# A two-layer transformer kernel: the third token tile ranked between the gate steps, loop loads begun inside the gates, dense products three panels behind the fetched rows

## The chip, the cores and the metric

One core of one Trainium2 chip runs the whole program in one launch. The metric is the device time of one execution in microseconds; lower is better. The engines of the core are named as the profile names them: PE is TensorE (PEld its weight loads), DVE is VectorE, ACT is ScalarE, POOL is GpSimd, SP is SyncE, which here only issues DMAs.

## The reference, cut to what matters

Two transformer blocks run over 512 tokens of width 1024. The change lies in the feed-forward layer at the end of the first block, a layer of product-key experts:

```python
x = x + merged @ w_out
x = x + peer_layer(rms_norm(x, norm_ffn_g), w_peer_q, peer_keys, peer_u, peer_v)
```

There are 16384 experts, numbered by a pair of keys (128 x 128). For every token and each of 8 heads the layer takes the 16 best of each of two key lists, forms the sums of pairs, keeps the 16 best pairs and turns them into gates with a softmax. So every token has 128 picks. Expert e has a row u[e] and a row v[e], each of 1024 floats; the token gets the sum over its picks of gate * gelu(x . u[e]) * v[e].

## The kernel before, in words

The layer stands in the block from line 1238 to line 1800, which all engines enter together. The 512 tokens are four tiles of 128. Two kinds of work are done at the same time:

- Tiles 0 and 1 (256 tokens, ND = 2) go **dense**. For each of 128 panels of 128 experts, `hidden` (lines 1758 to 1766) multiplies a panel of u (0.52 MB, three buffers `ud`) with the tokens, ScalarE's `panel` (1688) applies Gelu and parks the result in one of 17 places (`park`, NPK = 17). VectorE's `weigh_panel` (1607) multiplies it with the gates of that panel, and `outputs` (1768) multiplies it with a panel of v (0.52 MB, three buffers `vd`).
- Tiles 2 and 3 go by **fetched rows**. For each of their 256 picks GpSimd fetches 128 rows of u and 128 rows of v by an indirect DMA (0.52 MB each, eight buffers each). VectorE's `dot` (1614) takes the row products, ScalarE the Gelu, `weigh` (1626) the gates, `add_row` (1634) adds the row of v.

Ahead of that stands the making of the gates for the dense tiles. `rank` (1447) finds a tile's 16 best pairs per head, `finish` (1492) the softmax and the expert numbers, and `expert_rows` (1481) the row numbers of a fetched tile. The order before is ORD = 2, 0, 1: tile 2 first, so that its first rows can be fetched early; tile 3 is ranked in pieces inside the loop (`rank_last`, 1540, a generator of 23 pieces). Then 64 gate steps (1529 to 1538 on VectorE) build for four tokens each two sets of one-hot rows, which TensorE multiplies (line 1835) into a 128 x 128 table of gates per token. ScalarE makes every fourth of the column sets (1711 to 1718) and copies the result to a staging buffer (1728), of which there are two, each for eight steps. SyncE stores each full one (2.1 MB, eight stores, line 1380) to a DRAM tensor `gates` and later loads it back with the axes turned, 1 MB for eight panels at a time (`gj`, line 1388). Nine panels of u are parked ahead of the gate steps (NPK_A) and eight between them (NPK_B), two eighths of a panel after every second step.

The memory of the stages overlaps: the buffers `vd`, `gj`, the last two row buffers of u (`ulate`) and four of v (`vlate`) lie over the staging buffers and one-hot sets. So SyncE waits for all eight stores (lines 1381, 1382) before it loads anything of the loop, and GpSimd (1415 to 1417) before its seventh row of u. Six rows of u and four of v are fetched before that.

In the loop the order is written out by hand. For group g of 0 to 129 (lines 1656 to 1669) VectorE does `weigh_panel(g + 1)`, then in turn two `add_row` of group g - 2 and two `dot` of group g, then `weigh(g - 1)` and one piece of tile 3's ranking. SyncE for panel j (1383 to 1393) loads gates every eighth panel, then v of panel j when the products of panel j - 3 are done, then u of panel j + 17. At the end the four tiles are turned back by TensorE (`turn_out`, 1784) and added to x (`add`, 1646) in the order 2, 0, 1, 3.

Of the kernel before, what the change touches and what calls it, by code (L numbers as in the profile page):

```python
# [26 lines left out]
P = 128  # L27
T = 512
NT = T // P
# [48 lines left out]
def program(nc, io):  # L78
# [1159 lines left out]
    with ExitStack() as st:  # L1238
        NU, U_EARLY = 8, 6
        LAG = 2  # L1240
        G = 2
# [5 lines left out]
        NPK_A, NPK_B = 9, 8  # L1247
# [3 lines left out]
        BETWEEN, PART = NSTEP // NPK_B, 2  # L1251
        ORD = list(range(ND, ND + 1)) + list(range(ND)) + list(range(ND + 1, NT))
# [16 lines left out]
        for n, w in (("far", 2 * 2 * HEADS * TOPK * TOPK), ("idf", 2 * HEADS * 2 * TOPK), ("rest", HEADS * NCAND), ("cand", HEADS * NCAND),  # L1269
                     ("best", HEADS * TOPK), ("pos", HEADS * TOPK), ("posh", 2 * HEADS * TOPK), ("posx", 4 * HEADS * TOPK),  # L1270
                     ("posf", 2 * 2 * HEADS * TOPK), ("ptile", 2 * 2 * NPICK)):
# [12 lines left out]
        w_late = at - x0  # L1284
        size["ada_w"] = (size["urow"][0], (U_EARLY + 2) * D)
# [4 lines left out]
        def cut(name, dt=F32):  # L1290
# [13 lines left out]
        v_slot += [cut("vlate")[:, k * D:(k + 1) * D] for k in range(4)]  # L1304
# [10 lines left out]
        ptile = cut("ptile").rearrange("p (x a n) -> p x a n", x=2, a=2)  # L1315
# [5 lines left out]
        gj = cut("gj").rearrange("p (r s c t) -> p r s c t", r=2, s=NST, c=GB)  # L1321
# [4 lines left out]
        LATE_EXP = 20  # L1326
# [21 lines left out]
                 "off colhot_act c_zero c_act ada_rows ada_copied ada_columns")  # L1348
# [12 lines left out]
        def _(sp):  # L1361
# [4 lines left out]

            for g in range(6):
# [8 lines left out]
            for s in range(NST):  # L1376
                for j in range(NPK_A + RJ + s * NPK_B // NST, min(NPK, NPK_A + RJ + (s + 1) * NPK_B // NST)):
                    load_u(j)
                sp.wait_ge(S["copied"], (s + 1) * PER)
                sp.dma_start(gates_m[s], stage[:, s % 2]).then_inc(stored[s % 2], 16)  # L1380
            for b in range(2):
                sp.wait_ge(stored[b], 16 * NST // 2)
            for j in range(EXP_N):
                if j % GB == 0:
                    b = j // GB
                    if b >= 2:
                        sp.wait_ge(S["w"], (b - 1) * GB)
                    sp.dma_start(gj[:, b % 2], gates_m[:, :, j:j + GB].rearrange("s r c t -> r s (c t)")).then_inc(gj_landed[b % 2], 16)
                if j >= RJ:
                    sp.wait_ge(S["out"], j - RJ + 1)  # L1390
                sp.dma_start(vd[:, j % RJ], io["v"][j]).then_inc(vd_landed[j % RJ], 16)
# [9 lines left out]
        def _(pool):  # L1401
# [8 lines left out]
            def fetch_u(n):  # L1410
# [18 lines left out]
            for x in range(NT - 2):  # L1429
                pool.wait_ge(S["places"], x + 1)  # L1430
                pool.wait_ge(S["cand"], x + 2)
# [1019 lines left out]
```

## Time and profile before

| what | value |
|---|---|
| median of three timed runs | 2273.97 us (2273.53 to 2280.85) |
| the profiled execution, its own time | 2270.7 us |
| its span from the first to the last instruction | 2268.7 us |
| TensorE busy, share of the span | 85% |
| VectorE busy | 67% |
| GpSimd / ScalarE busy | 37% / 23% |
| mean of the DMA engines over the span | 286 GB/s |
| this layer: from its first instruction to the next stage's | 624.3 to 1830.5 us |
| the gate steps, first instruction to last store issued | 704.6 to 804.8 us |
| the expert loop, first dot to last addition | 818.0 to 1825.9 us |

All later times are microseconds from the start of the span. A timeline row gives start, length, engine, line, operation, what it writes and reads, how many instructions are merged (x), and in brackets how long the engine stood idle before it and who ended that. A row of the windows gives a stretch and its length, then for each engine the busy time and count, then the granted TensorE clock (1.00 is 2.4 GHz, 0.50 is 1.2 GHz), the share of the DMA engines' time and the GB/s that they moved.

### The profile page before, as it was taken

What the parts mean: (1) busy time and instruction counts of PE and PEld (TensorE: products, weight loads), DVE (VectorE), ACT (ScalarE), POOL (GpSimd) and SP (SyncE); (2) the same over time, 40 slices, a digit from 0 to 9 for tenths busy, and PEclk for the clock granted to TensorE, in tenths of its full rate; (3) what the DMA queues carried; (4) which work ended last, traced back from release to release, by engine and by line L of the source; (5) the groups of instructions that cost most, each with busy time, mean ns of one, the idle gap of its engine ahead of it and who ended that gap; (6) DMA issues with size and microseconds to landing.
All of it is one profiled execution on the core that took longest, in us unless ns stands there. A gap on an engine that the chain in (4) does not pass through costs nothing. (4 is left out here: it accounts for less than half of the span.)

```text
span 2268.7 us, 24638 instructions
## 1 busy us (share of the span) xinstructions
PE 1933.6 (85%) x8290; PEld 1326.6 (58%) x8290; DVE 1517.4 (67%) x3147; ACT 519.0 (23%) x1206; POOL 849.2 (37%) x638
## 2 busy tenths in 40 slices
PE   5997789959887979988899889888896659998987
PEld 3874568748656856655555555555552237754555
DVE  5468745468987966776666666666667778436654
ACT  3344122122135820010000000000000032336541
POOL 3430034333231044555555454555556613320002
PEclk8998589979979989999999999999998979999989
DMA  7987979676485589999999999999999932201002
GB/s 282 356 324 255 315 279 388 222 293 232 158 301 193 207 340 405 406 406 406 406 406 407 408 406 406 405 406 406 406 406 403 389 116 90 75 19 38 1 1 74
DMA packets 187404, 648.95 MB, mean 286 GB/s; under 512 B 19601, under 2 KB 36113, under 8 KB 186001
## 3 DMA queue, kind: packets, MB, share of 16 engines
q1 hardware_dynamic: 101888, 336.45, 39.0%
q0 software_dynamic: 73728, 268.47, 29.9%
q10 hardware_dynamic: 11664, 42.47, 5.4%
q8 instruction: 67, 1.10, 0.2%
q14 instruction: 57, 0.46, 0.1%
HBM read 561.33 MB, written 85.98 MB: 285 GB/s over the span
## 5 line engine op out<-in xcount | busy, mean ns | idle before, releaser
L1775 PE MATMUL ps<-arena 128*128 128x512 f32 x1024 | 499.1, 633 | 132.3 <-DVE arena L1612 112.8
L1623 DVE CUSTOM_DVE_ANT_0 arena<-arena 128x1024 bf16<-128x1024 f32 x256 | 313.8, 1226 | 279.4 <-DMA arena<-u_rows,u_row 162.9
L1764 PE MATMUL ps<-rows_n,arena 128*128 128x256 f32 x2048 | 468.7, 380 | 0.6 <-DMA arena<-in_u 0.6
L1764 PEld LDWEIGHTS ps<-rows_n,arena 128*128 128x128 f32 x2048 | 387.5, 191 | 100.0 <-issue 53.3
L1775 PEld LDWEIGHTS ps<-arena 128*128 128x128 f32 x1024 | 197.3, 200 | 379.8 <-issue 220.7
L1406 POOL DMA_INDIRECT arena<-u_rows,u_row x256 | 293.5, 1146 | 202.7 <-DMA gates<-arena 122.4
L1406 POOL DMA_INDIRECT arena<-in_v,expert x192 | 201.5, 1049 | 314.0 <-DVE arena L1644 296.0
L1644 DVE SCALAR_TENSOR_TENSOR arena<-arena,wt 128x1024 f32<-128x1024 f32 x192 | 245.7, 1280 | 0.4
L1739 ACT ACTIVATE ge<-dots 128x2 f32<-128x2 f32 x128 | 26.2, 205 | 903.7 <-DVE dots L1623 903.7
L192 DVE STREAM_TRANSPOSE tdst<-tsrc 128x1024 f32<-128x1024 f32 x128 | 155.3, 1230 | 86.8 <-DMA tsrc<-in_u 40.8
L237 POOL TENSOR_TENSOR in_wlo<-in_raw,in_whi 128x1024 fp32r<-128x1024 f32 x45 | 114.2, 2539 | 226.6 <-ACT in_whi L233 226.6
L237 POOL TENSOR_TENSOR mg_wlo<-mg_raw,mg_whi 128x1024 fp32r<-128x1024 f32 x32 | 79.7, 2492 | 239.5 <-ACT mg_whi L233 239.5
L488 PE MATMUL ps<-act_hi,in_whi 128*128 128x512 f32 x360 | 97.2, 414 | 32.0 <-PEq L258 16.0
L488 PEld LDWEIGHTS ps<-act_hi,in_whi 128*128 128x128 f32 x360 | 68.9, 196 | 50.9 <-issue 35.6
L237 POOL TENSOR_TENSOR o_wlo<-o_raw,o_whi 128x1024 fp32r<-128x1024 f32 x8 | 21.2, 2644 | 201.0 <-ACT o_whi L233 201.0
L488 PE MATMUL ps<-act_lo,in_whi 128*128 128x512 f32 x360 | 92.0, 398 | 0.0
L488 PE MATMUL ps<-act_hi,in_wlo 128*128 128x512 f32 x360 | 90.1, 392 | 0.0
L1406 POOL DMA_INDIRECT rows_n<-in_v,expert x64 | 67.5, 1055 | 57.6 <-DVE arena L1644 47.7
L233 ACT ACTIVATE in_whi<-in_raw 128x1024 fp32r<-128x1024 f32 x45 | 47.6, 1060 | 176.3 <-PE ps L488 175.8
L1612 DVE TENSOR_TENSOR arena<-arena 128x256 f32<-128x256 f32 x128 | 53.5, 419 | 39.6 <-DMA arena<-gates 39.2
L1644 DVE SCALAR_TENSOR_TENSOR arena<-rows_n,wt,arena 128x1024 f32<-128x1024 f32 x62 | 79.3, 1280 | 0.0
L488 PEld LDWEIGHTS ps<-act_lo,in_whi 128*128 128x128 f32 x360 | 69.2, 192 | 16.1
(444 smaller groups left out, 2780.9 us busy)
## 6 DMA issues: line engine op xcount, KB each, us to landing
tsrc<-in_u SPq DMA_DIRECT2D x128, 512.0 KB, 7.7
u_rows<-tdst SPq DMA_DIRECT2D x128, 512.0 KB, 6.3
arena<-in_u SPq DMA_DIRECT2D x128, 512.0 KB, 7.6
arena<-in_v SPq DMA_DIRECT2D x128, 512.0 KB, 7.6
in_raw<-in_panels ACTq DMA_DIRECT2D x37, 512.0 KB, 3.7
gates<-arena SPq DMA_DIRECT2D x8, 2048.0 KB, 8.7
arena<-gates SPq DMA_DIRECT2D x16, 1024.0 KB, 18.6
mg_raw<-in_panels ACTq DMA_DIRECT2D x28, 512.0 KB, 6.7
```

The lines of the kernel that those rows point to most:

```text
L192: nc.vector.transpose(tdst[:, x % NDST].rearrange("p (x l) -> p x l", l=32), blocks[:, :, b]).then_inc(self.turned, 1)
L233: nc.scalar.activation(self.hi[:, i % 2], self.raw[:, i % RING], ACT.Copy).then_inc(self.hi_ready, 1)
L237: nc.gpsimd.tensor_tensor(self.lo[:, i % 2], self.raw[:, i % RING], self.hi[:, i % 2].bitcast(F32), ALU.subtract).then_inc(self.lo_ready, 1)
L488: mm = nc.tensor.matmul(bank, w[:, i % 2, k - ks[0] + s.get("w0", 0)], a[:, k], start=x == 0 and k == ks[0], stop=x == 2 and k == ks[-1])
L1406: nc.gpsimd.indirect_dma_start(out=dst, out_offset=None, in_=table, in_offset=bass.IndirectOffsetOnAxis(ap=rows[:, t, k:k + 1], axis=0)).t ...
L1612: nc.vector.tensor_tensor(w, w, gj[:, b % 2, :, j % GB], ALU.mult).then_inc(S["w"], 1)
L1623: nc.vector.tensor_tensor_reduce(out=junk[:, n % 2], in0=u_slot[n % NU], in1=hrows[:, n // NPICK], scale=1.0, scalar=0.0, op0=ALU.mult, op ...
L1644: nc.vector.scalar_tensor_tensor(out=out, in0=row, scalar=by, in1=out, op0=ALU.mult, op1=ALU.add).then_inc(S["pv"], 1)
L1739: nc.scalar.activation(ge[:, j % 2], dots[:, j % 2], ACT.Gelu).then_inc(S["gelu"], 1)
L1764: mm = nc.tensor.matmul(ps[:, j % 2, 0:TD], ud[:, j % RJ, k], rows_n2[:, 0, k], start=k == 0, stop=k == KD - 1)
L1775: mm = nc.tensor.matmul(ps[:, 4 + 2 * t + c], park[:, j % NPK, t * P:(t + 1) * P], vd[:, j % RJ, c * T:(c + 1) * T], start=j == 0, stop=j ...
```

## The change

- VectorE ranks tiles 0 and 1 first, in their natural order (ORD is gone). Tile 2 is ranked by the generator that before served tile 3 alone (now `rank_pieces(t)`): six pieces stand between `finish(0)` and `finish(1)`, two more before the copies of the turned indices, and the other fifteen after every even gate step up to step 28. The last piece gives the row numbers of tile 2, so GpSimd's first ten rows come after it.
- Six panels are parked ahead of the gate steps and eleven between them; TensorE's parts are spread evenly over the steps.
- The buffers are laid out anew: the three `vd` and the first late row buffer lie over the first staging buffer only, `gj1` over the one-hot sets, `gj0` and `vlast` over neither.
- Before the last store SyncE waits for the stores of the first staging buffer, loads the first three panels of v and 7/8 of the first gates; the last eighth is copied by ScalarE from the staging buffer (`late_gates`). GpSimd fetches the seventh row of u after the stores of the first buffer, and the fifth row of v after all stores. Later loads of gates are issued four panels earlier.
- In the loop `weigh_panel` runs LEAD = 3 groups later against dots and rows.
- At the end tiles 2 and 3 are turned and added before tiles 0 and 1.

```diff
+        LEAD = 3
-        NPK_A, NPK_B = 9, 8
+        NPK_A, NPK_B = 6, 11
-        BETWEEN, PART = NSTEP // NPK_B, 2
-        ORD = list(range(ND, ND + 1)) + list(range(ND)) + list(range(ND + 1, NT))
+        parked_by = lambda n: n * NPK_B * KD // NSTEP
...
-        for n, w in (("vd", RJ * D), ("gj", 2 * GB * TD), ("ulate", (NU - U_EARLY) * D), ("vlate", 4 * D)):
+        for n, w in (("vd", RJ * D), ("ulate", (NU - U_EARLY) * D), ("vlate", 3 * D), ("gj1", GB * TD), ("gj0", GB * TD), ("vlast", D)):
...
+            def load_v(j):
+                if j >= RJ:
+                    sp.wait_ge(S["out"], j - RJ + 1)
+                sp.dma_start(vd[:, j % RJ], io["v"][j]).then_inc(vd_landed[j % RJ], 16)
+
+            def load_gates(b, n):
+                sp.dma_start(gj[b % 2][:, 0:n], gates_m[0:n, :, b * GB:(b + 1) * GB].rearrange("s r c t -> r s c t")).then_inc(gj_landed[b % 2], 16)
...
             for s in range(NST):
                 for j in range(NPK_A + RJ + s * NPK_B // NST, min(NPK, NPK_A + RJ + (s + 1) * NPK_B // NST)):
                     load_u(j)
+                if s == NST - 1:
+                    sp.wait_ge(stored[0], 16 * NST // 2)
+                    for j in range(RJ):
+                        load_v(j)
+                    sp.wait_ge(stored[1], 16 * (NST // 2 - 1))
+                    load_gates(0, s)
                 sp.wait_ge(S["copied"], (s + 1) * PER)
                 sp.dma_start(gates_m[s], stage[:, s % 2]).then_inc(stored[s % 2], 16)
-            for b in range(2):
-                sp.wait_ge(stored[b], 16 * NST // 2)
             for j in range(EXP_N):
-                if j % GB == 0:
+                b = j // GB + 1
+                if j % GB == GB // 2 and b * GB < EXP_N:
+                    if b == 1:
+                        sp.wait_ge(S["built"], NSTEP)
+                        sp.wait_ge(stored[1], 16 * NST // 2)
+                    else:
                         sp.wait_ge(S["w"], (b - 1) * GB)
+                    load_gates(b, NST)
...
                 if n == U_EARLY:
-                    for b in range(2):
-                        pool.wait_ge(stored[b], 16 * NST // 2)
+                    pool.wait_ge(stored[0], 16 * NST // 2)
...
+                if n == 4:
+                    pool.wait_ge(S["late_gates"], 1)
+                    pool.wait_ge(stored[1], 16 * NST // 2)
...
-            for x in range(NT - 1):
-                rank(x)
-                if x:
-                    finish(x - 1)
-            finish(NT - 2)
+            rank(0)
+            rank(1)
+            finish(0)
+            third = rank_pieces(ND)
+            for x in range(6):
+                next(third)
+            finish(1)
...
+            for x in range(2):
+                next(third)
             v.wait_ge(S["turned"], 1)
...
                 ins.then_inc(S["colhot"], 1)
+                if n % 2 == 0:
+                    next(third, None)
...
                 v.wait_ge(gj_landed[b % 2], 16 * (b // 2 + 1))
+                if j == 0:
+                    v.wait_ge(S["late_gates"], 1)
...
-            weigh_panel(0)
             for g in range(EXP_N + 2):
-                if g + 1 < EXP_N:
-                    weigh_panel(g + 1)
+                if g + 1 >= LEAD:
+                    weigh_panel(g + 1 - LEAD)
...
+                if g == 2:
+                    gate_exp(0)
                 if g >= 2:
                     panel(g - 2)
-                if g == 2:
-                    gate_exp(0)
             gate_exp(1)
...
-                if n % BETWEEN == 0 and n:
-                    panel(NPK_A + n // BETWEEN - 1)
-            panel(NPK - 1)
+                while parked_by(n) >= (parked + 1) * KD:
+                    panel(NPK_A + parked)
+                    parked += 1
+                if n == THIRD_EXP:
+                    gate_exp(ND)
+            act.wait_ge(S["copied"], NSTEP)
+            nc.scalar.activation(gj[0][:, NST - 1], stage[:, (NST - 1) % 2, 0:GB], ACT.Copy).then_inc(S["late_gates"], 1)
+            for p in range(parked, NPK_B):
+                panel(NPK_A + p)
...
-                if j + NPK < EXP_N:
-                    panel(j + NPK)
+                if j >= LEAD and j - LEAD + NPK < EXP_N:
+                    panel(j - LEAD + NPK)
...
-                t = (ND, 0, 1, ND + 1)[x]
+                t = (ND, ND + 1, 0, 1)[x]
...
-                if n % PART == PART - 1:
-                    k = KD // (BETWEEN // PART) * (n % BETWEEN // PART)
-                    hidden(NPK_A + n // BETWEEN, range(k, k + KD // (BETWEEN // PART)))
+                for c in range(parked_by(n), parked_by(n + 1)):
+                    hidden(NPK_A + c // KD, [c % KD])
```

## Rows read from the trace of the kernel before

**Rows 1.** The page, bytes moved in 40 equal slices of the span.

```profile
GB/s 282 356 324 255 315 279 388 222 293 232 158 301 193 207 340 405 406 406 406 406 406 407 408 406 406 405 406 406 406 406 403 389 116 90 75 19 38 1 1 74
```

**Rows 2.** Windows: last gate steps, loop's start, loop; last columns clock, DMA share, GB/s.

```profile
750.00:800.00 50.00, 47.57 (x333) 42.87 (x333) 47.24 (x132) 44.95 (x103) 0.00 (x0) 1.00 0.54 212
...
800.00:805.00 5.00, 4.80 (x32) 4.00 (x32) 2.84 (x8) 3.85 (x8) 0.00 (x0) 1.00 0.01 3
805.00:810.00 5.00, 0.00 (x0) 0.00 (x0) 0.00 (x0) 0.39 (x1) 0.00 (x0) 0.80 0.97 410
810.00:815.00 5.00, 0.00 (x0) 0.00 (x0) 0.00 (x0) 0.00 (x0) 2.62 (x3) 0.50 0.52 147
...
1100.00:1700.00 600.00, 536.86 (x1775) 334.98 (x1774) 390.48 (x594) 35.37 (x148) 315.25 (x295) 0.98 1.03 406
```

**Rows 3.** Timeline of SyncE's and GpSimd's issues; then landing of the gates' eight stores.

```profile
745.08 0.43 SPq L1380 DMA_DIRECT2D gates<-arena  x1
...
804.77 0.32 SPq L1380 DMA_DIRECT2D gates<-arena  x1
...
811.77 0.93 POOL L1406 DMA_INDIRECT arena<-u_rows,u_row  x1 [122.37 <-DMA gates<-arena]
...
DMA to landing us min/median/max: 6.3/8.7/10.1
```

**Rows 4.** Timeline of VectorE ahead of the gate steps.

```profile
652.05 0.29 DVE L1474 TENSOR_SCALAR arena<-arena 128x256 f32<-128x256 f32 x1
658.36 0.29 DVE L1497 TENSOR_REDUCE gsum<-gate 128x8 f32<-128x128 f32 x1 [6.01 <-ACT gate L1686]
...
663.63 0.29 DVE L1483 SCALAR_TENSOR_TENSOR expert<-arena 128x128 uint32<-128x128 f32 x1
...
665.02 0.29 DVE L1450 CAST arena<-idx 128x256 f32<-128x256 uint32 x1
...
672.45 1.51 DVE L1175 MAX8 arena<-arena 128x8 f32<-128x112 f32 x8
...
683.66 0.29 DVE L1497 TENSOR_REDUCE gsum<-gate 128x8 f32<-128x128 f32 x1
...
703.35 0.42 DVE L1525 COPY i1T<-ps 128x256 f32<-128x256 f32 x1 [1.14 <-PE ps L1781]
...
704.60 0.69 DVE L1533 TENSOR_TENSOR arena<-cf,i1T 128x512 f32<-128x512 f32 x1
```

**Rows 5.** Timeline of ScalarE, the second of the gates' Exps.

```profile
677.14 0.31 ACT L1686 ACTIVATE gate<-gate 128x128 f32<-128x128 f32 x1
```

**Rows 6.** Timeline of VectorE in the gate steps, one step and the next one's start.

```profile
730.48 0.69 DVE L1533 TENSOR_TENSOR arena<-cf,i1T 128x512 f32<-128x512 f32 x1
731.09 0.86 DVE L1537 TENSOR_SCALAR arena<-cf,i2T,gT 128x128 f32<-128x128 f32 x3
731.86 0.68 DVE L1533 TENSOR_TENSOR arena<-cf,i1T 128x512 f32<-128x512 f32 x1
```

**Rows 7.** Timeline of TensorE in the gate steps: two panel parts, two steps, two parts.

```profile
709.36 1.03 PE L1764 MATMUL ps<-rows_n,arena 128*128 128x256 f32 x4
710.23 2.13 PE L1835 MATMUL ps<-arena 128*128 128x128 f32 x16
712.20 1.03 PE L1764 MATMUL ps<-rows_n,arena 128*128 128x256 f32 x4
```

**Rows 8.** Timeline of VectorE in the loop, one piece of tile 3's ranking.

```profile
938.71 0.71 DVE L1592 TENSOR_TENSOR arena<-cb,arena 128x512 f32<-128x512 f32 x1
939.45 0.69 DVE L1595 TENSOR_REDUCE cb<-arena 128x32 f32<-128x512 f32 x1
```

**Rows 9.** Timeline of the loop's end: last awaited row, last panel, last dot, additions.

```profile
1803.89 1.30 DVE L1623 CUSTOM_DVE_ANT_0 arena<-arena 128x1024 bf16<-128x1024 f32 x1 [1.18 <-DMA arena<-u_rows,u_row]
...
1810.75 3.70 PE L1775 MATMUL ps<-arena 128*128 128x512 f32 x8 [1.39 <-DVE arena L1612]
...
1819.11 1.23 DVE L1623 CUSTOM_DVE_ANT_0 arena<-arena 128x1024 bf16<-128x1024 f32 x1
...
1825.90 3.76 DVE L1651 TENSOR_TENSOR xT<-ps,xT 128x512 f32<-128x512 f32 x6
```

More of the change, by code:

```diff
@@ L1284, in program @@
         w_late = at - x0
+        half_stage = EXP_N * TS
+        assert size["ulate"][0] + D == size["stage"][0] + half_stage and size["gj1"][0] == size["rowm"][0]
+        assert size["gj0"][0] == size["colm"][0] + size["colm"][1]
         size["ada_w"] = (size["urow"][0], (U_EARLY + 2) * D)
@@ L1303, in program @@
         v_slot += [cut("vrow")[:, k * D:(k + 1) * D] for k in range(2)]
-        v_slot += [cut("vlate")[:, k * D:(k + 1) * D] for k in range(4)]
+        v_slot += [cut("vlate")[:, k * D:(k + 1) * D] for k in range(3)] + [cut("vlast")]
         NV = len(v_slot)
@@ L1427, in fetch_v @@
                 fetch(v_slot[n % NV], v_rows, expert, n, v_landed[n % NV])
-            for x in range(NT - 2):
+            for x in range(ND):
                 pool.wait_ge(S["places"], x + 1)
-                pool.wait_ge(S["cand"], x + 2)
+                if x == 0:
+                    pool.wait_ge(S["cand"], 2)
                 for a in range(2):
@@ L1474, in rank @@
                 nc.vector.tensor_scalar(posf[:, x % 2], posf[:, x % 2], STRIDE, None, ALU.mult).then_inc(S["places"], 1)
-                v.wait_ge(S["places"], x + 1)
-                if x == NT - 2:
-                    for a in range(2):
-                        ins = distances(nc.vector, x, a)
-                    step(ins)
             def expert_rows(t, tile):
@@ L1605, in rank_last @@
                 expert_rows(t, l_tile)
+            rank(0)
[5 more added lines that the diff above has]
+            finish(1)
+            a, b = VEC["ada_b"][0], VEC["norm_g_2"][0]
+            v.wait_ge(S["ada_columns"], 6)
+            step(nc.vector.scalar_tensor_tensor(out=mod[:], in0=ps[:, 7, 0:24], scalar=float(P), in1=vecs[:, a:a + 24],
+                                                op0=ALU.mult, op1=ALU.add))
+            step(nc.vector.tensor_scalar(gain2[:], mod[:, 8:16], 1.0, None, ALU.add))
+            nc.vector.tensor_tensor(gain2[:], gain2[:], vecs[:, b:b + KD], ALU.mult)
+            for x in range(2):
+                next(third)
+            v.wait_ge(S["turned"], 1)
+            for a, dst in enumerate((i1T, i2T, gT)):
+                nc.vector.tensor_copy(dst[:], ps[:, 4 + a, 0:TD])
+            nc.vector.tensor_scalar(less_gT[:], ps[:, 6, TB - 1:TD:TB], -1.0, None, ALU.mult).then_inc(S["copied_t"], 1)
+            v.wait_ge(S["copied_t"], 1)
+            iota = cst("iota")
+            for n in range(NSTEP):
+                if n >= 2:
+                    v.wait_ge(S["built"], n - 1)
+                s = slice(n * TB, (n + 1) * TB)
+                nc.vector.tensor_tensor(rowm[:, n % 2], iota.unsqueeze(1).broadcast_to([P, TB, EXP_N]),
+                                        i1T[:, s].unsqueeze(2).broadcast_to([P, TB, EXP_N]), ALU.is_equal).then_inc(S["rowhot"], 1)
+                for x in range(TB - 1):
+                    c = n * TB + x
+                    ins = nc.vector.tensor_scalar(colm[:, n % 2, x], iota, i2T[:, c:c + 1], gT[:, c:c + 1], ALU.is_equal, ALU.mult)
+                ins.then_inc(S["colhot"], 1)
+                if n % 2 == 0:
+                    next(third, None)
             def weigh_panel(j):
@@ L1722, in _ @@
             last_column(1)
+            parked = 0
             for n in range(NSTEP):
@@ L1825, in _ @@
             turn(1, lambda t: turn_in[:, 1, t])
-            pe.wait_ge(S["gates"], ND + 1)
+            pe.wait_ge(S["gates"], ND)
             turn(2, lambda t: gate[:, t].rearrange("p h k -> p (h k)")).then_inc(S["turned"], 1)
```

73 lines of the change are left out of this document (19 added, 54 removed).

## The prediction

> **What bounds the kernel now.** I read the slices of the page first. From slice 15 to slice 30 the bytes moved stand flat near 406 GB/s [rows 1]: this is the expert loop, and one window over 600 us of it gives 406 GB/s with the DMA engines' share above 1 [rows 2]. Ahead of it, slices 10 to 14 move only 158 to 340 GB/s. So the loop ends when its bytes are through, and the change can gain in two ways only: the full rate must begin earlier, or the path behind the last bytes must become shorter. The total of bytes stays (but for 0.13 MB), so each MB moved before the point at which the full rate begins is worth 1 / 0.4055 = 2.47 us.
>
> The windows around the loop's start [rows 2] show what there is to win. From 800 to 805 us nothing moves (3 GB/s), from 805 to 810 the last store of the gates does, from 810 to 815 there is a hole (147 GB/s). The queue rows say why: the store is issued at 804.77, and GpSimd stands 122.37 us until 811.77 for the stores to land [rows 3]; SyncE stands for the same landing. 5 x 0.003 + 5 x 0.410 + 5 x 0.147 = 2.80 MB pass between 800 and 815, where 6.1 MB could.
>
> **Part 1: the third tile leaves the front of the gates.** VectorE's rows ahead of the gates [rows 4] run in one chain: rank, rank, finish (which first idles 6.01 us for an Exp), rank of the third tile from 665.02 with its own two subtractions up to 683.66, finish twice with a second wait for an Exp between, copies, and the first gate step at 704.60.
> The new chain, with the same durations: the first two ranks end at 652.34 as before. The Exp of the first tile now stands ahead of the Gelu panel on ScalarE, so it is ready. Finish takes 658.36 to 663.63 plus 0.29 less overlap, 5.3 us, so 657.6. Six pieces of the third tile follow (two conversions, candidates, first search, half of the replacement). In the trace the same work up to the second search takes 665.02 to 672.45 plus 1.51 = 8.9 us; two pieces (half a replacement, an estimated 1.0, and the search of 1.51) come later, so six are 6.4 us: 664.0. Now VectorE must wait: the second Exp ends at 677.14 + 0.31 = 677.45 [rows 5], behind TensorE's row products and panel 3, which this change does not move. So the six pieces cost nothing, with 13.4 us of idle as their cover; without it they would cost 6.4. GpSimd's subtractions for the second tile begin at 652.3 and have 25 us; on VectorE the pair took under 5. Then finish (682.75), the three small steps (0.6), two pieces (2.5), 685.9. TensorE's turns end near 684.7 and are hidden. The copies and the first step: 704.60 - 703.35 = 1.25, so the gates begin at 687.15 instead of 704.60, **17.45 us earlier**. The three panels that leave this front (9 parked becomes 6) were hidden behind VectorE and give nothing.
>
> **Part 2: the gate steps get longer.** Before, five stores stand between 745.08 and 804.77 [rows 3], eight steps apart: 59.69 / 40 = 1.49 us per step. VectorE needs 1.38 for one from start to start, 0.69 and 0.86 less their overlap, up to 1.45 without any; say 1.41 [rows 6]. TensorE needs 0.985 for the four gate products (712.20 - 710.23 for two steps) and 0.435 for one of the panel's eight parts (710.23 - 709.36 for two) [rows 7]. Eight panels over 64 steps are one part per step, 1.42; eleven are 1.375 parts, **1.58**.
> VectorE gets 15 more pieces, one after each even step up to step 28. Eight of them are a subtraction and a reduction, 938.71 to 939.45 plus 0.69 and a gap, 1.45 each, 11.6 [rows 8]. The others: the third tile's whole rank and finish cost 18.64 + 6.66 = 25.3 us in one go [rows 4], of which 9.0 are the large subtractions and reductions; of the 16.3 left, 8.9 are spent ahead of the gates, so about 7. Sum 18.6. For 30 steps VectorE is the slower: 30 x 1.41 + 18.6 = 60.9 us (2.03 per step, TensorE has 0.45 of slack). For 34 more TensorE is: 34 x 1.60 (0.02 for jitter) = 54.4. With 1.5 us for TensorE's part of step 29 the gates end at 687.15 + 60.9 + 1.5 + 54.4 = 803.95, and the last store is issued near 803.8 (TensorE's last panel parts and ScalarE's last copy run beside each other); before it is issued at 804.77. So of 17.45 us **only about 1 is left**. Bounds: jitter as before (1.49 against 1.42, 5%) costs 2 us more, none at all gives back 0.7.
>
> **Part 3: the loop's first loads begin inside the gates.** Of the stores, the fastest lands 6.3 us after its issue, the median 8.7 [rows 3]. The last store would be issued at 803.8, the one before it eight TensorE steps earlier, at 791.0, with nothing beside it, so it lands at 797.3. Then SyncE issues three value panels (1.57 MB) and 7/8 of the first gates (0.92 MB), GpSimd one row (0.52 MB); at 803.8 comes the last store (2.1 MB) and right behind it three panels of u (1.57 MB). These 6.7 MB keep the engines full from about 799.7 (1.1 us to the first byte and 1.3 lost in the ramp, as the hole of before shows) to 816; the last store lands by 812 and the rows follow. By 815 the change has moved 15.3 x 0.4055 = 6.20 MB where before moved 2.80. 3.40 MB are 8.4 us; with the 0.13 MB that are copied on ScalarE and never read back, **8.7 us**. This holds the 1 us of part 2 in it: a gate stage that ends later takes it away one for one. VectorE's new wait for the first gates stands behind four dots now, not ahead of them; the wait on the landing of a row near 826 stops VectorE, but the queues are filled by then.
> The bound below: if the loads of a kilobyte per run are slow or the ramp repeats, 3 us less, 5.7. Above: the median landing is not met by a faster one, so no more than 1 us on top.
>
> **Part 4: rows three panels ahead.** At equal bytes three value panels less have been loaded, 1.57 MB, so a given row lands 3.9 us earlier; VectorE's last wait for a row is at 1803.89, from there on it runs through [rows 9]. But the end grows. Before: last dot starts 1819.11, ends 1820.3; the last additions end at 1825.90 + 3.76 = 1829.66, **9.3 us** behind it. After: behind the last dot come two more panel weights (2 x 0.4), so the last panel is weighed at +3.6; TensorE does the last two panels back to back from +0.5, 2 x 3.70, to +7.9; then ScalarE's copies and three tiles turned and added one after the other (1.1 to turn the first, 3 x 1.25 to add): **+12.7**. So +3.4 - 3.9 = **-0.5 us**. Bounds: nothing of the 3.9 (VectorE had been the limit anyhow), +3.4; nothing of the growth, -3.9.
>
> **Sum.** -8.7 - 0.5 = -9.2. The third tile's ten early rows (5.2 MB) now fall into the gates' steps 29 to 37 beside a store; if that store lands late, ScalarE waits for its buffer. 5.2 + 2.1 + 0.5 MB take 19 us at the full rate, against 12.8 us of eight steps plus the 4 us head start of the rows: 0 to 2 us, I take 0.5. Sum **-8.7**, rounded to -9. The profiled execution took 2270.7 (span 2268.7); the median of the three timed runs is 2273.97, 3.3 higher. 2273.97 - 9 = **2265**.
>
> **Rivals.**
> A, the tail is paid in full: the last rows before were taken at VectorE's own pace, so nothing lands usefully earlier. Then -8.7 (loads) + 3.4 (tail) + 0.5 (late store) = -4.8, and with the jitter of before -2.8: **2270**. For it: from 1803.89 on there is no idle on VectorE. Against: at 1803.89 there still was one. 0.25.
> B, slower, TensorE's clock falls among the interleaved steps. There TensorE has gaps of about 0.45 us per step that it lacks now. At the half rate (1.2 of 2.4 GHz) a step costs 3.17, over VectorE's 2.03; in all 30 steps +34 us, so -9 + 34 = +25, **2299**. It decides from 8 steps at the half rate on. For it: after a stand of some us the clock falls (the window 810 to 815 shows 0.50 [rows 2]). Against: the stretch 750 to 800 ran at granted 1.00 with TensorE busy 47.57 of 50 us, and the loop's 600 us at 0.98 with 536.86 [rows 2].
> This is where the Trainium skill speaks against the change: "TensorE: Matmul & The Clock Gate", section "A second HAM failure mode", says that frequent short idles between groups of matmuls can make the clock swing between its two levels. By that rule B would be the likely case; the trace so far shows falls only behind long stands. 0.06.
> C, the change does not do what it says: the loads ahead of the loop only queue behind each other, the gates end 2 to 4 us late by jitter and the late store, and the tail is even. -9 + 4 + 3 = -2, **2272**. 0.12.
> My forecast: 0.57.
>
> **How the numbers follow.** About 0.3%, 6.8 us, is what a measurement of this kernel can tell from no change; faster means under 2267.2. The forecast's own spread, 2259 to 2269, is on that side with some 0.52 of its 0.57; A adds 0.08. Faster 0.60, same 0.32, slower 0.08 (B, and what C may miss). Below, the bounds of the parts add up to -9.2 - 3.4 (no growth of the tail) - 1 (landing) - 0.7 (no jitter) = -14.3, 2259.7; above stand A and C, 2272. On either side I add the 3.3 that lie between the profiled execution and the median: 2256 to 2275.
>
> **What would show it.** Right: the first gate step near 687; the step at 2.0 us for 30 steps and 1.6 behind; the last store near 804; GB/s over 380 from 800 on without a hole; the end of the last dot to the end of the additions 12 to 13 us. Wrong: gates that end after 808 (part 2), a second hole before 815 (part 3), a granted clock under 0.9 in the first half of the gates (B), or a last row that is taken no earlier, counted from the loop's full rate, than before (A).

## The result and the profile after

The changed kernel takes 2271.44 us (median of 20 runs, 2265.72 to 2275.67), the kernel before on the same chip 2277.85 (20 runs). The ratio is 0.9978, 95% interval 0.9967 to 0.9988: **5.0 us faster** (2.7 to 7.5), where 9 were forecast. That is inside the 0.3% that were called no change; the time itself lies inside the stated 2256 to 2275. (The two medians are 6.4 apart; all comparisons below go by the ratio.) The profiled execution took 2269.39 us, its span is 2267.5.

The page's slices after [rows 1]:

```profile
GB/s 268 367 324 255 307 279 386 231 298 218 172 287 122 302 376 405 407 408 406 406 405 406 406 406 407 407 406 406 406 405 403 345 115 89 75 19 38 1 1 74
```

A slice is 56.7 us long, and the flat stretch begins with slice 15 in both kernels; the gain shows only in the bytes ahead of it: slices 13 and 14 have 302 and 376 for 207 and 340, slice 12 has 122 for 193. The windows of the changed kernel [rows 2] (busy time of TensorE, its weight loads, VectorE, ScalarE and GpSimd, then granted clock, DMA share, GB/s):

```profile
750.00:800.00 50.00, 49.95 (x351) 45.35 (x351) 46.77 (x131) 44.71 (x103) 11.15 (x10) 1.00 0.84 326
800.00:805.00 5.00, 3.42 (x24) 2.89 (x22) 5.00 (x11) 2.91 (x8) 0.00 (x0) 1.00 1.02 384
805.00:810.00 5.00, 0.98 (x1) 0.50 (x2) 2.14 (x6) 0.20 (x1) 0.00 (x0) 0.68 1.03 377
810.00:815.00 5.00, 4.97 (x8) 1.83 (x6) 4.96 (x10) 0.20 (x1) 0.91 (x1) 0.64 0.97 401
...
1100.00:1700.00 600.00, 533.86 (x1769) 334.16 (x1769) 387.73 (x591) 35.52 (x148) 308.97 (x293) 0.98 1.03 406
```

The hole between 800 and 815 is gone (384, 377 and 401 GB/s for 3, 410 and 147), and the loop runs at the same 406 GB/s. The queues say why, SyncE's and GpSimd's issues in the changed kernel [rows 3]:

```profile
797.29 1.28 SPq L1372 DMA_DIRECT2D arena<-in_v  x3
798.61 0.43 SPq L1375 DMA_DIRECT2D arena<-gates  x1
803.22 0.34 SPq L1396 DMA_DIRECT2D gates<-arena  x1
...
797.53 0.94 POOL L1422 DMA_INDIRECT arena<-u_rows,u_row  x1 [34.88 <-DMA gates<-arena]
```

Three value panels and the first gates are queued 5.9 and 4.6 us ahead of the last store, and so is GpSimd's first row behind its wait (5.7 us). VectorE ahead of the gates [rows 4]:

```profile
654.95 3.43 DVE L1512 TENSOR_TENSOR gate<-gate,gsum 128x128 f32<-128x128 f32 x1
...
679.66 0.29 DVE L1510 TENSOR_REDUCE gsum<-gate 128x8 f32<-128x128 f32 x1 [10.57 <-ACT gate L1700]
...
689.21 0.69 DVE L1611 TENSOR_TENSOR arena<-cf,i1T 128x512 f32<-128x512 f32 x1
...
749.00 0.68 DVE L1611 TENSOR_TENSOR arena<-cf,i1T 128x512 f32<-128x512 f32 x1
```

These times need one correction: work that the change doesn't touch puts the layer's begin at another time in each execution. It is VectorE's first conversion, at 624.33 in the profile of before and at 626.58 here:

```profile
626.58 0.42 DVE L1469 CAST arena<-idx 128x256 f32<-128x256 uint32 x1 [0.78 <-PEq L1226]
```

So the gates begin 2.25 less than 689.21 shows, at 686.96 on the clock of before. All comparisons of places below are counted from the layer's begin. What the transfers have done is the sum over the layer's first 1100 us, from the DMA view of 624.33 to 1724.33 (before) and of 626.58 to 1726.58 (changed):

```profile
DMA packets 121274, 413.66 MB, mean 376 GB/s; under 512 B 11967, under 2 KB 27327, under 8 KB 120190
```

```profile
DMA packets 122225, 417.46 MB, mean 380 GB/s; under 512 B 12087, under 2 KB 27319, under 8 KB 121141
```

3.80 MB more, at 0.406 MB per us **9.4 us of lead**. At the other end of the loop [rows 9] the changed kernel's timeline shows:

```profile
1799.30 1.23 DVE L1638 CUSTOM_DVE_ANT_0 arena<-arena 128x1024 bf16<-128x1024 f32 x1 [1.31 <-DMA arena<-u_rows,u_row]
...
1805.65 1.23 DVE L1638 CUSTOM_DVE_ANT_0 arena<-arena 128x1024 bf16<-128x1024 f32 x1 [0.94 <-DMA arena<-u_rows,u_row]
...
1811.82 1.23 DVE L1638 CUSTOM_DVE_ANT_0 arena<-arena 128x1024 bf16<-128x1024 f32 x1 [0.15 <-DMA arena<-u_rows,u_row]
...
1813.52 8.83 PE L1796 MATMUL ps<-arena 128*128 128x512 f32 x16 [2.48 <-DVE arena L1627]
...
1822.39 2.07 ACT L1768 ACTIVATE arena<-ps 128x512 f32<-128x512 f32 x4 [9.09 <-PE ps L1796]
...
1824.72 2.48 DVE L1666 TENSOR_TENSOR xT<-ps,xT 128x512 f32<-128x512 f32 x4 [0.17 <-PE ps L1817]
```

The last dot product ends at 1813.05, 1186.5 us into the layer for 1196.0 before: 9.5 earlier, which is the lead and nothing more. The last addition ends at 1827.20, so **14.15 us** follow the last dot product, for 9.32 before: 4.8 more. -9.5 + 4.8 = -4.7 in this execution, next to the 5.0 of the runs. That the two agree so closely is partly luck: a second profile of the same kernel, below, has half the lead.

### The profile page after: what moved, and what is told of

It is laid out like the page before. It is cut to its first block and busy times, and to the rows that moved or that the text cites. A ratio compares the mean times of both kernels' runs of the same rounds, so it can differ in the third digit from the quotient of the medians.

```text
span 2267.5 us, 24661 instructions
## 1 busy us (share of the span) xinstructions
PE 1933.9 (85%) x8290; PEld 1321.3 (58%) x8290; DVE 1522.9 (67%) x3159; ACT 517.4 (23%) x1206; POOL 844.5 (37%) x638
## 5 line engine op out<-in xcount | busy, mean ns | idle before, releaser
L1785 PE MATMUL ps<-rows_n,arena 128*128 128x256 f32 x2048 | 474.4, 381 | 0.9 <-DMA arena<-in_u 0.9
L1796 PEld LDWEIGHTS ps<-arena 128*128 128x128 f32 x1024 | 197.1, 201 | 388.2 <-issue 215.5
L1856 PE MATMUL ps<-arena 128*128 128x128 f32 x512 | 70.8, 282 | 15.3 <-DVE arena L1615 9.0
L1856 PEld LDWEIGHTS ps<-arena 128*128 128x128 f32 x512 | 65.9, 194 | 26.4 <-DVE arena L1611 19.1
```

The source lines that it names most:

```text
L1785: mm = nc.tensor.matmul(ps[:, j % 2, 0:TD], ud[:, j % RJ, k], rows_n2[:, 0, k], start=k == 0, stop=k == KD - 1)
L1796: mm = nc.tensor.matmul(ps[:, 4 + 2 * t + c], park[:, j % NPK, t * P:(t + 1) * P], vd[:, j % RJ, c * T:(c + 1) * T], start=j == 0, stop=j ...
L1856: mm = nc.tensor.matmul(ps[:, 2 + n % 2, x * P:(x + 1) * P], rowm[:, n % 2, x], colm[:, n % 2, x], start=True, stop=True)
```

## Experiments

The theory: early loads and the third tile's place give a lead in bytes, which the last dot product follows one for one; the lag and the order of the last turns bring the last row no earlier and are paid behind the last dot product. The main rival: the transfers set the end whatever the dense products do, so a lag that is given back gains nothing. All runs stand against the kernel before on the same chip; ratios are turned into us with its 2276 us.

**The lag given back before the end.**

```diff
-                if g + 1 >= LEAD:
-                    weigh_panel(g + 1 - LEAD)
+                goal = min(EXP_N, g + 2 - LEAD + sum(g >= c for c in (112, 116, 120)))
+                while weighed < goal:
+                    weigh_panel(weighed)
+                    weighed += 1
...
-                t = (ND, ND + 1, 0, 1)[x]
+                t = (ND, 0, 1, ND + 1)[x]
```

Here and below the order of the turns is changed in `add` and `turn_out` alike; one of the two lines is shown.

> The changed kernel, with the lag of three panels given back before the loop ends: one more panel is weighed in each of groups 112, 116 and 120, and the last part is turned last again, as before the change. Theory (the early loads gained 9.3 us of bytes, and the lag costs it back behind the last dot product): the last panel is weighed beside the last rows, the stretch behind the last dot product falls from 14.2 us to about 9 or 10, and the time is about 3.5 us under the changed kernel, 8 us under the kernel before. Rival (the transfers set the end, and panels that are moved forward only push rows back by as much): the last dot product ends about 4 us later, what is behind it shrinks by as much, and the time is that of the changed kernel within 1 us.

Measured: 0.9968 (0.9957 to 0.9978), 7.3 us under the kernel before, 2.3 under the changed one. The last dot product stays 7.6 us early with a lead of 8.5, and what follows it is 9.34 us. So the lag's price can be taken back without losing the lead; the rival falls in the profile, while the intervals of the times still overlap.

**A lag of one, with the new order of turns.**

```diff
-        LEAD = 3
+        LEAD = 1
...
-                if g + 1 >= LEAD:
+                if LEAD <= g + 1 < LEAD + EXP_N:
```

> The changed kernel with the dense products one panel behind the place that they had before, instead of three. Theory (the lag costs its panels at the end and brings nothing elsewhere): two of three panels' dense work leave the stretch behind the last dot product, which falls from 14.2 us to about 11, and the time is 2 to 3.5 us under the changed kernel. Rival one (transfers set the end): within 1 us of it. Rival two (the lag is what lets the early loads keep their lead at the loop's start, since fetched rows need no panel ahead of them): the lead of 9.3 us is smaller by 2 us or more in the windows behind the gates, and the time is that of the changed kernel or above.

Measured: 0.9975 (0.9963 to 0.9986), 0.7 us under the changed kernel, where 2 to 3.5 were expected; by the time alone rival one could stand. The profile speaks against it. The lead is 10.3 us, the last dot product 10.2 early: rival two falls, the lag isn't what keeps the lead. But 12.42 us follow, not 11. TensorE in this kernel:

```profile
1808.25 3.70 PE L1796 MATMUL ps<-arena 128*128 128x512 f32 x8 [1.39 <-DVE arena L1627]
1819.46 5.38 PE L1817 MATMUL ps<-cf,arena 128*128 128x128 f32 x24 [7.52 <-DVE arena L1659]
```

The last panel's products end at 1811.95, ahead of the last dot product's end (1813.75). Then TensorE stands 7.5 us for VectorE's last row sums, since the fourth tile is now turned second, and the turns of the first two tiles queue behind it. This is a cost that my theory had not seen; the last run of this section tests it.

**The early loads moved behind the last store.**

```diff
-                if s == NST - 1:
-                    sp.wait_ge(stored[0], 16 * NST // 2)
-                    for j in range(RJ):
-                        load_v(j)
-                    sp.wait_ge(stored[1], 16 * (NST // 2 - 1))
-                    load_gates(0, s)
...
+            for b in range(2):
+                sp.wait_ge(stored[b], 16 * NST // 2)
+            load_gates(0, NST - 1)
+            for j in range(RJ):
+                load_v(j)
...
-                    pool.wait_ge(stored[0], 16 * NST // 2)
+                    for b in range(2):
+                        pool.wait_ge(stored[b], 16 * NST // 2)
```

> The changed kernel with the loop's first loads moved back behind the last store of the gates, on both queues; the third tile's place and the lag stay. Theory (the gain is the bytes that move between the first early load and the last store): the transfers reach their full rate some 6 us later, the lead of 9.3 us over the kernel before falls to about 3.5 us, and the time rises by 5 to 6 us over the changed kernel, to that of the kernel before or 1 us above it. Rival (the early loads only stand in the queues, and the gain is the gates' earlier end): less than 2 us above the changed kernel.

Measured: 1.0001 (0.9990 to 1.0011), 5.2 us above the changed kernel, as the theory had it. The lead in its profile is only 0.8 us; of what is missing there, some 2.8 us are a second Exp that came later in this execution.

**The lag alone, in the kernel before.** This is the test of the forecast's own step.

```diff
+        LEAD = 3
...
-            weigh_panel(0)
...
-                if g + 1 < EXP_N:
-                    weigh_panel(g + 1)
+                if g + 1 >= LEAD:
+                    weigh_panel(g + 1 - LEAD)
...
-                if j + NPK < EXP_N:
-                    panel(j + NPK)
+                if j >= LEAD and j - LEAD + NPK < EXP_N:
+                    panel(j - LEAD + NPK)
...
-                t = (ND, 0, 1, ND + 1)[x]
+                t = (ND, ND + 1, 0, 1)[x]
```

> The kernel before with the lag of three panels alone, and the order of the last turns that goes with it; the third tile and the loop's first loads stay where they were. Theory (the lag only moves dense work behind the last dot product): the stretch behind the last dot product grows from 9.3 us to 13 or 14, and the time is 4 to 5 us over the kernel before. The forecast's step (rows land 3.9 us earlier for a tail that is 3.4 us longer): within 1 us of the kernel before. Rival (the lag is a gain by itself, since rows run ahead and the dense products wait less): below it by over 1 us.

Measured: 1.0008 (0.9997 to 1.0019), 1.8 us above; the interval holds both 0 and 4, so the time decides nothing. The profile does. No lead (413.61 MB for 413.66), and the last dot product is 0.4 us **later** than before, where the forecast wanted it 3.9 earlier; 12.45 us follow it. The end of the loop in its timeline, and in the windows below it (columns as above):

```profile
1814.83 1.23 DVE L1624 CUSTOM_DVE_ANT_0 arena<-arena 128x1024 bf16<-128x1024 f32 x1 [0.51 <-DMA arena<-u_rows,u_row]
...
1821.76 1.23 DVE L1624 CUSTOM_DVE_ANT_0 arena<-arena 128x1024 bf16<-128x1024 f32 x1 [1.27 <-DMA arena<-u_rows,u_row]
...
1823.46 7.13 PE L1775 MATMUL ps<-arena 128*128 128x512 f32 x16 [1.54 <-DVE arena L1613]
```

```profile
1816.00:1818.00 2.00, 1.48 (x3) 0.68 (x4) 1.66 (x5) 0.20 (x1) 0.00 (x0) 0.93 0.60 229
1818.00:1820.00 2.00, 2.00 (x4) 0.87 (x3) 1.93 (x3) 0.00 (x0) 0.00 (x0) 0.50 0.06 25
1820.00:1822.00 2.00, 1.92 (x4) 0.47 (x2) 0.73 (x2) 0.00 (x0) 0.00 (x0) 0.71 0.07 27
```

The last dot product waits 1.27 us for its row in a stretch in which a share of 0.06 to 0.07 of the DMA engines works: one of 16. In the kernel before the same windows show one engine alone from 1814 to 1822, with VectorE taking the last rows one behind the other at its own 2.4 us each; VectorE's last dot product (1820.34) and that engine (1822.41) end some 2 us apart. What this engine brings can be counted there: from 1814.2 on it moves 51 packets of 4 KB and 7 of 4 bytes, one of them behind every eighth of 4 KB. A fetch is 128 rows of 4 KB, so eight packets are a sixteenth of it. A fetch is spread over all 16 engines, then, and is complete when the slowest has brought its part.

Inside the loop the rows do run ahead, as the forecast wanted. Counted from the layer's begin, the 100th of the 256 dot products starts 10.0 us earlier with the lag alone than in the kernel before, the 200th 7.2, the 250th 3.4, and the last 0.4 later. The lag doesn't move the engine that is left behind: it ends 1198.5 us into the layer, for 1198.1 before. Rows that are ahead on 15 engines don't help the last dot product.

**The changed kernel without any lag**, run twice, the second time beside the changed kernel once more.

```diff
-        LEAD = 3
+        LEAD = 0
...
+            weigh_panel(0)
             for g in range(EXP_N + 2):
-                if g + 1 >= LEAD:
-                    weigh_panel(g + 1 - LEAD)
+                if g + 1 < EXP_N:
+                    weigh_panel(g + 1)
...
-                t = (ND, ND + 1, 0, 1)[x]
+                t = (ND, 0, 1, ND + 1)[x]
```

> The changed kernel without any lag: the dense products stand where they stood before the change (and the last turns in their old order); the third tile between the gates' steps and the early loads stay. Theory (the loads gain, and the lag only costs): the last dot product ends some 8 to 9 us earlier than in the kernel before, the stretch behind it is 9.3 us as there, and the time is 2 to 3 us under the changed kernel, 7 to 8 us under the kernel before. Rival (the loop's first panels have to wait for the last gates, so rows that run ahead at its start are worth their price): the transfers show a gap behind the gates, and the time is that of the changed kernel or above.

> The changed kernel without the lag once more, now beside the changed kernel itself. Theory: 2 to 3 us under the changed kernel, 7 to 8 us under the kernel before. Rival: within 1 us of the changed kernel.

> The changed kernel once more, beside the other two. Theory: 5 us under the kernel before as in the first comparison; the last dot product 9 to 10 us earlier when the second tile's exponential comes at the same time, and a stretch of 12.4 to 14.2 us behind it.

Measured: without the lag 0.9972 (0.9956 to 0.9987) and 0.9958 (0.9944 to 0.9971), the changed kernel beside the second 0.9984 (0.9970 to 0.9998). So without the lag it is 6.4 and 9.6 us under the kernel before, the changed kernel 5.0 and 3.6: the lag costs about 4 us (8.0 - 4.3). The two comparisons differ: 1.4 us lie between the kernels in the first, 6.0 in the second, where they ran beside each other and 2 to 3 were expected. Behind the last dot product stand 9.33 and 10.20 us, against 14.15 and 14.14. The second profile of the changed kernel is of an execution with a smaller lead, 4.6 us; its last dot product is 4.0 us early, not the 9 to 10 expected, and again follows the lead. 14.14 us behind it leave nothing of the gain in that execution.

**The third tile ranked ahead of the gates**, with and without the lag. Eleven panels stay among the gates' steps, unlike in the kernel before.

```diff
-            for x in range(2):
-                next(third)
+            for x in third:
+                pass
...
-                if n % 2 == 0:
-                    next(third, None)
...
+            gate_exp(ND)
...
-                if n == THIRD_EXP:
-                    gate_exp(ND)
```

> The changed kernel with the third tile ranked ahead of the gates, as before the change; the early loads and the lag stay. Theory (the gates' earlier begin pays only by the 3.8 us by which their last store is earlier, and the early loads go with that store): the gates begin some 17 us later, their steps are shorter, the last store comes 3 to 4 us later, and the time is 2.5 to 4 us above the changed kernel. Rival (steps cost the same with or without the third tile's pieces, so all of the 17 us counts): over 10 us above it. Rival two (the third tile's place is worth nothing): within 1 us of it.

> The changed kernel without the lag and with the third tile ranked ahead of the gates: of the three parts the early loads alone are left. Theory (each part shifts the transfers by what it frees, and they add up): the last store comes where it came before, the bytes lead by 2 to 4 us, the last dot product comes that much earlier, the stretch behind it is 9.3 us, and the time is 2 to 4 us under the kernel before. Rival (the early loads need the lag or the third tile's place to keep their lead): within 1 us of the kernel before.

Measured: with the lag 0.9998 (0.9983 to 1.0014), 4.6 us above the changed kernel, as expected but for 0.6; without it 1.0003 (0.9989 to 1.0017), where 2 to 4 us under the kernel before were expected: a miss. The eleven panels show there: from the first gate step to the last store 103.3 us pass in both (706.59 to 809.92 without the lag), for 100.2 before (704.60 to 804.77 [rows 3, 4]). That takes back half of the 5.9 us by which the first loads precede the store; the lead is 2.4 and 1.4 us.

**The third tile's place alone**: the kernel without any lag, with the loads moved behind the last store as above.

> The changed kernel without the lag and without the early loads: of the three parts the third tile's place between the gates' steps alone is left. Theory: the last store comes 3 to 4 us earlier than in the kernel before, all transfers of the loop with it, and the time is 3 to 4 us under the kernel before. Forecast on record: the last store is about 1 us earlier, and so is the end.

Measured: 0.9984 (0.9969 to 1.0000), 3.6 us under the kernel before. The last store comes 173.5 us into the layer, for 180.4 before. In the nine profiles with the third tile ranked among the steps it comes after 173.5 to 179.4 us (mean 176.5). With the third tile ahead of the gates and the same eleven panels, the two runs above, it comes after 180.7 and 184.8 us (mean 182.8). The three profiles that keep the front and the steps of the kernel before have 177.2 to 180.9 (mean 179.5). So the third tile's place is worth some 6 us, the eleven panels take back half, and some 3 are left, not the 1 of the forecast. With so few profiles these are rough sizes.

**More instructions, in the kernel before.** What is the lone DMA engine busy with?

```diff
                 nc.scalar.activation(ge[:, j % 2], dots[:, j % 2], ACT.Gelu).then_inc(S["gelu"], 1)
+                for x in range(24):
+                    act.wait_ge(S["dot"], G * j + 1 + x % G)
```

> The kernel before with 24 more waits on ScalarE for each of the loop's 128 panels, all for dot products that are already there, so that only the number of instructions grows (3072 more). At the end of the loop of the kernel before one DMA engine of 16 works alone for 8 us (share 0.06 to 0.07, 27 GB/s). Theory (that engine also brings the instructions, falls behind the other 15 over the loop, and its part of the last rows sets the end): the stretch in which one engine works alone grows by 4 to 8 us, dot products at the end wait for DMA, and the time rises by 2 to 6 us. Rival (the straggler comes from the rows or panels themselves): the stretch stays within 1 us of 8 us and the time within 1 us of the kernel before.

The windows of the kernel before, and then of this one:

```profile
1814.00:1816.00 2.00, 0.45 (x2) 0.00 (x0) 1.97 (x5) 0.20 (x1) 0.00 (x0) 1.00 0.07 27
1816.00:1818.00 2.00, 0.00 (x0) 0.00 (x0) 2.00 (x4) 0.00 (x0) 0.00 (x0) 1.00 0.07 27
1818.00:1820.00 2.00, 0.00 (x0) 0.00 (x0) 2.00 (x2) 0.00 (x0) 0.00 (x0) 0.58 0.06 25
```

```profile
1814.00:1816.00 2.00, 0.01 (x1) 0.00 (x0) 1.97 (x4) 0.20 (x1) 0.00 (x0) 1.00 0.13 51
1816.00:1818.00 2.00, 0.00 (x0) 0.00 (x0) 2.00 (x4) 0.00 (x0) 0.00 (x0) 1.00 0.13 51
1818.00:1820.00 2.00, 0.00 (x0) 0.00 (x0) 2.00 (x4) 0.00 (x0) 0.00 (x0) 0.61 0.10 39
```

Neither expectation held. The time is 1.0002 (0.9988 to 1.0016) and the stretch is no longer, but **two** engines work in it instead of one (0.13, 51 GB/s). In 600 us of the loop one of the two instruction queues went from 13 to 20 packets of 8 KB. No other profile has two engines behind for more than 2 us. In both of these kernels an 8 KB instruction packet follows without a gap on the last row packet of the stretch (at 1822.42 and 1822.02), as if it had stood in the lone engine's queue. That engines fall behind through instruction transfers fits all this; that the first lone engine has this cause is not shown, since its stretch did not grow.

**A lag of one with the old order of turns**, the test of what the second run left open.

```diff
-                t = (ND, ND + 1, 0, 1)[x]
+                t = (ND, 0, 1, ND + 1)[x]
```

> The kernel with a lag of one panel, now with the last turns in their old order (the fourth tile's rows last). In the run with a lag of one and the new order, the last panel's products were through at 1811.95, ahead of the last dot product's end at 1813.75, and yet 12.4 us followed, because the fourth tile is turned second and the turns of the first two tiles queue behind it. Theory (there the order of the turns alone makes the tail): the first two tiles are turned beside the last rows, the stretch behind the last dot product falls from 12.4 to 9.3 or 10.2 us, the last dot product stays at the lead of the bytes, and the time is 2 to 3 us under that of the lag of one with the new order, 7 to 8 us under the kernel before. Rival (the lag itself makes the tail): the stretch stays at 12 us.

Measured: 0.9959 (0.9945 to 0.9974), 9.3 us under the kernel before. 9.32 us follow the last dot product instead of 12.42, and that one edit is all that differs from the second run. TensorE turns the first two tiles at 1817.08 now, beside VectorE's last row sums:

```profile
1817.08 2.13 PE L1817 MATMUL ps<-cf,arena 128*128 128x128 f32 x16 [1.43 <-ACT arena L1768]
...
1821.38 3.75 DVE L1666 TENSOR_TENSOR xT<-ps,xT 128x512 f32<-128x512 f32 x6
```

So at a lag of one the order of the turns makes all that is added to the tail. At a lag of three the panels' products themselves end 9.3 us behind the last dot product in the changed kernel (1822.35) and 7.6 in the kernel with the lag alone, so there the lag is enough for it.

All profiles in one table (us; lead in bytes over the layer's first 1100 us, last dot product and end of the additions against the kernel before):

| kernel | lead | last dot product | behind it | end | time, ratio |
|---|---|---|---|---|---|
| before | 0 | 0 | 9.3 | 0 | 1 |
| changed | 9.4 | -9.5 | 14.2 | -4.7 | 0.9978 |
| changed, again | 4.6 | -4.0 | 14.1 | +0.8 | 0.9984 |
| lag given back | 8.5 | -7.6 | 9.3 | -7.6 | 0.9968 |
| lag one, new turns | 10.3 | -10.2 | 12.4 | -7.1 | 0.9975 |
| lag one, old turns | 8.6 | -8.0 | 9.3 | -8.1 | 0.9959 |
| no lag | 8.2 | -7.9 | 9.3 | -7.9 | 0.9972 |
| no lag, again | 8.5 | -7.9 | 10.2 | -7.0 | 0.9958 |
| third tile alone | 6.1 | -5.8 | 9.3 | -5.8 | 0.9984 |
| loads alone | 1.4 | -0.8 | 10.2 | +0.1 | 1.0003 |
| lag alone | -0.1 | +0.4 | 12.4 | +3.5 | 1.0008 |
| loads late | 0.8 | -0.1 | 12.4 | +3.1 | 1.0001 |
| third tile first | 2.4 | -3.3 | 12.4 | -0.1 | 0.9998 |
| more instructions | 3.1 | -3.5 | 9.3 | -3.5 | 1.0002 |

In all fourteen the last dot product follows the lead within 1 us, with a lag and without one. The lead itself differs by several us between executions of one kernel (9.4 and 4.6 for the changed one; 3.1 for the kernel with more instructions, which changes nothing ahead of the loop), so a profile's end is no time of the kernel. What stands behind the last dot product is steadier: 9.3 to 10.2 us with the old order of turns, 12.4 to 14.2 with the new one.

## Why the prediction was wrong

The forecast was 9 us for a gain of 5. The step that failed is **part 4, "a given row lands 3.9 us earlier"**, and with it "from there on it runs through". Rows in the middle of the loop are indeed taken earlier; the last row, on which the sum counted, is not. In the five profiles that end with the lag of three the last dot product comes 0.8 us earlier to 0.7 later than the lead alone would put it, not 3.9 earlier, and it waits for its row in each of them (0.15 to 1.27 us). VectorE's wait at 1803.89 [rows 9] was read as the last word of the transfers; it was not, because VectorE's own pace and the DMA engine that is left behind end nearly together, and either holds the last row alone. Part 4, put at -0.5, came to +4.7 in the first profile.

The other terms of the sum:
- Part 4, the tail: forecast 12.7 us, measured 14.15. The difference is one term. The last two panels were put at 2 x 3.70 = 7.4 us; they took 8.83, since TensorE began them behind a stand of 2.48 us at the half clock (0.50 in a window of 1814 to 1816). In the other three profiles with a lag of three 12.45 us followed, as forecast; with the lag alone the two panels took 7.13. A second cause was not seen at all: at a lag of one the new order of the turns makes 12.4 us by itself.
- Part 1: 687.15 forecast, 686.96 measured. The Exp is the cover, as said: 10.57 us of idle, although L1512 took 3.43 us instead of 0.29. In the second profile the Exp came 2.1 us later in the layer and the gates began at 689.0, so hitting the place to 0.2 us was luck.
- Part 2: VectorE's 30 steps 689.21 to 749.00, 59.8 for 60.9. The steps behind them 1.53 instead of 1.60 (32 steps from the store at 754.30 to the one at 803.22). The last store 800.97 on the clock of before, for 803.8: 1.1 us less in the first 30 steps and 34 x 0.07 = 2.4 in the others are 3.5, of which 0.7 went elsewhere. In the second profile the store came at 803.0.
- Part 3: 8.7 us forecast, 9.4 measured, and 4.6 in the second profile. That the first came so close is luck in part. The 8.7 held 1 us for the gates' earlier end, where some 3 came, and so 7.7 for the early loads. Moving these back costs 5.2 us of the time with the lag, and 2.8 and 6.0 without it (6.4 and 9.6 less 3.6); the lead falls to 0.8 with the lag, but from 8.2 and 8.5 only to 6.1 without it.
- The late store: 0.5 forecast; ScalarE waited once for a buffer, 0.4 us.

So the sum is -9.4 - 0.1 + 4.8 = -4.7 in the first profile; in the second it is -4.6 + 0.6 + 4.8 = +0.8. The times, 5.0 and 3.6 us under the kernel before, are nearest to **rival A**, priced at -4.8 and given 0.25; its reason, that VectorE had set the pace of the last rows, was half of it. Rival C fell: the last store came earlier than forecast, not 2 to 4 us late, and the tail was not even. Rival B fell by the granted clock: apart from the first 10 us of the gates (0.83), every window of the steps with the third tile has 1.00, with TensorE busy for 7.6 to 8.7 of 10 us. Two of these windows of the changed kernel:

```profile
710.00:720.00 10.00, 7.60 (x51) 6.12 (x49) 9.83 (x24) 6.94 (x17) 0.00 (x0) 1.00 0.29 107
...
740.00:750.00 10.00, 7.77 (x53) 6.24 (x53) 9.83 (x32) 8.29 (x17) 1.13 (x2) 1.00 0.66 258
```

The Trainium skill, "TensorE: Matmul & The Clock Gate", section "A second HAM failure mode", says that frequent short idles between groups of matmuls can make the clock swing; with idles of 0.8 to 1.3 us behind each second step this trace shows no such swing.

## What to carry to other kernels

In a loop that transfers bound, count the bytes moved a fixed time after the stage's begin. Here the last item moved by that lead, within 1 us in fourteen profiles; what is put ahead of what within the same bytes moved items in the middle by 7 to 10 us and the last one hardly. What then counts is what is still queued behind the last item, and there a reordering is paid in full: here the turns' order alone cost 3 us at a lag of one, and the lag of three with it about 4. Undo the parts of a change one at a time: the version with early loads and the third tile's place, but the old end (0.9972 and 0.9958), is 6.4 and 9.6 us under the kernel before, and 1.4 and 6.0 under the changed one.

## What the runs showed of the hardware

- At the end of a loop at 406 GB/s one DMA engine of 16 is some 8 us behind the others in the kernel before (share 0.06 to 0.07, 25 to 27 GB/s); with more instructions on ScalarE's queue there were two. It ended 1198.1 us into the layer, and 1198.5 with the lag alone, though the rows in the middle of that loop ran 7 to 10 us ahead.
- The multiplication L1512 took 3.43 us instead of 0.29, beside GpSimd's subtractions, which run from 654.56, two in 7.35 us. It ended at 658.38, with the first of the two (654.56 + 3.68 = 658.24). With the loads late it began at 655.71, took 2.69 and ended at 658.40. The Trainium skill, "SBUF — State Buffer", section "SBUF: two separate sides", says that VectorE and GpSimd share a pair of ports as a lock, which the one that starts first holds for a whole instruction; the trace agrees: GpSimd's began 0.39 us ahead of L1512.
- TensorE's clock fell to the half rate (1.2 of 2.4 GHz, granted 0.50 from 1802 to 1806 and from 1814 to 1816) at the loop's end in the changed kernel, where the last panels came in pairs behind stands of 3.50 and 2.48 us; 16 products took 10.05 and 8.83 us there, 7.4 at the full rate (2 x 3.70).
